# Gate sums of a product-key expert layer as two products of rounded operands, with their factors built on VectorE

## The diff under test

- The gate is split on VectorE into a rounded part and its rest (`gate_parts`), and `hot2` becomes two tiles of rounded numbers, `hot2_hi` and `hot2_lo`: VectorE makes each by one operation, (difference equal to 0) times gate part. TensorE takes two fp32r products for each token in place of one in fp32. ScalarE's Square and Relus go.
- GpSimd still makes the difference, into one buffer. It also makes the first half of each tile's rest all through this stage; VectorE makes the second.
- ScalarE copies the sums of tiles to come into the activations; VectorE multiplies those that are done, as before.
- ScalarE's wait for the search comes before tile 46 in place of 43, and five groups go with six tiles in place of four with five.

```diff
@@ -31,7 +31,7 @@
 EPS = 1e-6
 NEG = -1e30
 LOWEST = -3.0e38
-U_BEFORE_EXP = 43
+U_BEFORE_EXP = 46
 U_BEFORE_TURN = U_BEFORE_EXP + 2
 U_BEFORE_HOT = U_BEFORE_EXP + 3
 GROUP = 4
...
@@ -104,7 +104,7 @@
 N_GROUPS = T // GROUP
 
 
-GROUP_AFTER = [U_BEFORE_HOT + 5 * g // 4 for g in range(N_GROUPS)]
+GROUP_AFTER = [U_BEFORE_HOT + 6 * g // 5 for g in range(N_GROUPS)]
 
 
 ADA_AFTER = [n for n in range(32) if n % 4 != 3] + [n for n in range(32, 76) if not 36 <= n < 40]
...
@@ -213,7 +213,8 @@
 
     acts = sb("acts", [NKEYS, T])
     keys = sb("keys", [2, P])
-    slotT = sb("slotT", [4, T])
+    slotT = sb("slotT", [3, T])
+    gate_parts = sb("gate_parts", [2, T], dt=F32R)
     with ExitStack() as four:
         top_v = sb("top_v", [2 * PEER_HEADS, TOPK], four)
         top_i = sb("top_i", [2 * PEER_HEADS, TOPK], four, U32)
...
@@ -226,8 +227,8 @@
         zsum = sb("zsum", [TT, PEER_HEADS], four)
         slot2 = sb("slot2", [TT, 3, SLOTS], four)
     with ExitStack() as five:
-        hot1 = [sb(f"hot1_{b}", [GROUP, NKEYS], five) for b in range(2)]
-        hot2 = [sb(f"hot2_{b}", [GROUP, NKEYS], five) for b in range(4)]
+        hot1, hot2_hi, hot2_lo = ([sb(f"{n}_{b}", [GROUP, NKEYS], five, F32R) for b in range(2)] for n in ("hot1", "hot2_hi", "hot2_lo"))
+        hot2_off = sb("hot2_off", [GROUP, NKEYS], five)
     g_hi, g_lo = sb("g_hi", [2, T], dt=F32R), sb("g_lo", [2, T], dt=F32R)
 
 
...
@@ -301,7 +302,10 @@
     def rest_at(j, n):
         if FIRST_U <= j < FIRST_U + U_BEFORE_TURN:
             return rest_by_gpsimd, 2 * (j - FIRST_U) + n + 1
-        return rest_by_vector, 2 * (j if j < FIRST_U else j - U_BEFORE_TURN) + n + 1
+        if FIRST_U <= j < FIRST_V:
+            beyond = j - FIRST_U - U_BEFORE_TURN
+            return (rest_by_vector, 2 * FIRST_U + beyond + 1) if n else (rest_by_gpsimd, 2 * U_BEFORE_TURN + beyond + 1)
+        return rest_by_vector, 2 * (j if j < FIRST_U else j - NKEYS) + (NKEYS - U_BEFORE_TURN if j >= FIRST_V else 0) + n + 1
 
     def used_at(j, n=1):
         return 2 * j + n + 1
...
@@ -865,13 +870,14 @@
         def gates_of(g):
             b = g % 4
             nc.tensor.wait_ge(hot1_made, g + 1)
-            nc.tensor.wait_ge(hot2_made, g + 1)
+            nc.tensor.wait_ge(hot2_made, 2 * g + 2)
             if g >= 4:
-                nc.tensor.wait_ge(hot_gated, 2 * (g - 3))
+                nc.tensor.wait_ge(hot_gated, g - 3)
             else:
-                nc.tensor.wait_ge(slots_ready, 2 * TT)
+                nc.tensor.wait_ge(slots_ready, 3 * TT)
             for n in range(GROUP):
-                step = mm(banks[4 + b][:, chunk(n)], hot2[b][:, n, :], hot1[g % 2][:, n, :], start=True, stop=True)
+                mm(banks[4 + b][:, chunk(n)], hot2_hi[g % 2][:, n, :], hot1[g % 2][:, n, :], start=True, stop=False)
+                step = mm(banks[4 + b][:, chunk(n)], hot2_lo[g % 2][:, n, :], hot1[g % 2][:, n, :], start=False, stop=True)
             step.then_inc(hot_summed, 1)
 
         nc.tensor.wait_ge(pq_copied, PEER_HEADS + RING + 1)
...
@@ -1273,15 +1279,11 @@
                 step = act(acts[:, n, gated:T], bank[:, gated:T], ACT.Gelu)
             step.then_inc(u_gelu, 1)
 
-        def hot_second(g):
-            b = g % 4
-            nc.scalar.wait_ge(hot2_diff, g + 1)
-            act(hot2[b][:, :, :], hot2[b][:, :, :], ACT.Square).then_inc(scalar_chain, 1)
-            nc.scalar.wait_ge(scalar_chain, chain())
-            for n in range(GROUP):
-                at = g * GROUP + n
-                step = act(hot2[b][:, n, :], hot2[b][:, n, :], ACT.Relu, scale=slotT[:, 3, at:at + 1], bias=slotT[:, 1, at:at + 1])
-            step.then_inc(hot2_made, 1)
+        def hot_copy(g):
+            ready, group = GROUP_AFTER[g] + 1, slice(g * GROUP, (g + 1) * GROUP)
+            gates_in = banks[4 + g % 4][:, :].rearrange("p (n e) -> p e n", n=GROUP)
+            nc.scalar.wait_ge(hot_summed, g + 1)
+            nc.scalar.copy(acts[:, ready:NKEYS, group], gates_in[:, ready:NKEYS, :]).then_inc(hot_copied, 1)
 
         load_table(ACT.Gelu)
         round_tile(FIRST_U + 1)
...
@@ -1297,10 +1299,10 @@
                 act(flat, flat, ACT.Exp).then_inc(best_exp, 1)
                 load_table(ACT.Gelu)
             round_tile(FIRST_U + n + 1)
-            if n + 1 in GROUP_AFTER:
-                hot_second(group_after(n + 1))
+            if n - 1 in GROUP_AFTER:
+                hot_copy(group_after(n - 1))
             if n == NKEYS - 1:
-                nc.scalar.wait_ge(hot_gated, 2 * N_GROUPS)
+                nc.scalar.wait_ge(hot_gated, N_GROUPS)
                 nc.scalar.copy(g_hi[:, 0, :], acts[:, 0, :]).then_inc(g_rounded, 1)
             u_gelu_of(n)
         load_table(ACT.Sqrt)
...
@@ -1897,12 +1899,14 @@
         for t in range(TT):
             tt(slot2[:, t, 1, :].rearrange("p (h k) -> p h k", h=PEER_HEADS), best2[:, t, :, :],
                zsum[:, t, :].unsqueeze(2).to_broadcast([P, PEER_HEADS, TOPK]), ALU.mult).then_inc(gates2_ready, 1)
-        rest_tile(FIRST_U + U_BEFORE_TURN)
+        rest_half(FIRST_U + U_BEFORE_TURN, 1)
         for t in range(TT):
             nc.vector.wait_ge(slots_turned, t + 1)
             turned = banks[4 + t][:, 0:3 * P].rearrange("p (n k) -> p n k", n=3)
-            nc.vector.tensor_copy(slotT[:, 0:3, chunk(t)], turned).then_inc(slots_ready, 1)
-            ts(slotT[:, 3, chunk(t)], turned[:, 1, :], -1.0, None, ALU.mult).then_inc(slots_ready, 1)
+            nc.vector.tensor_copy(gate_parts[:, 0, chunk(t)], turned[:, 1, :]).then_inc(slots_ready, 1)
+            nc.vector.tensor_copy(slotT[:, :, chunk(t)], turned).then_inc(slots_ready, 1)
+            nc.vector.wait_ge(slots_ready, 3 * t + 2)
+            tt(gate_parts[:, 1, chunk(t)], slotT[:, 1, chunk(t)], gate_parts[:, 0, chunk(t)], ALU.subtract).then_inc(slots_ready, 1)
 
         def hot_first(g):
             if g >= 2:
...
@@ -1911,29 +1915,42 @@
             tt(hot1[g % 2][:, :, :], iota.unsqueeze(1).to_broadcast([P, GROUP, NKEYS]),
                first.unsqueeze(2).to_broadcast([P, GROUP, NKEYS]), ALU.is_equal).then_inc(hot1_made, 1)
 
+        def hot_second(g):
+            if g >= 2:
+                nc.vector.wait_ge(hot_summed, g - 1)
+            nc.vector.wait_ge(hot2_diff, g + 1)
+            for hot2, gates_in in ((hot2_hi, gate_parts[:, 0, :]), (hot2_lo, gate_parts[:, 1, :])):
+                gate = gates_in[:, g * GROUP:(g + 1) * GROUP]
+                stt(hot2[g % 2][:, :, :], hot2_off[:, :, :], 0.0, gate.unsqueeze(2).to_broadcast([P, GROUP, NKEYS]),
+                    ALU.is_equal, ALU.mult).then_inc(hot2_made, 1)
+
         def multiply_gates(g):
             ready, group = GROUP_AFTER[g] + 1, slice(g * GROUP, (g + 1) * GROUP)
             gates_in = banks[4 + g % 4][:, :].rearrange("p (n e) -> p e n", n=GROUP)
-            nc.vector.wait_ge(hot_summed, g + 1)
-            nc.vector.tensor_copy(acts[:, ready:NKEYS, group], gates_in[:, ready:NKEYS, :]).then_inc(hot_gated, 1)
             nc.vector.wait_ge(u_gelu, ready)
+            nc.vector.wait_ge(hot_copied, g + 1)
             done = acts[:, 0:ready, group]
             tt(done, gates_in[:, 0:ready, :], done, ALU.mult).then_inc(hot_gated, 1)
 
         def multiply_tile(n):
             gated = gated_tokens(n)
             nc.vector.wait_ge(u_gelu, n + 1)
-            nc.vector.wait_ge(hot_gated, 2 * (gated // GROUP))
+            nc.vector.wait_ge(hot_copied, gated // GROUP)
             tt(acts[:, n, 0:gated], banks[n % RING][:, 0:gated], acts[:, n, 0:gated], ALU.mult).then_inc(u_gated, 1)
 
-        nc.vector.wait_ge(slots_ready, 2 * TT)
+        nc.vector.wait_ge(slots_ready, 3 * TT)
         hot_first(0)
+        hot_second(0)
         for n in range(U_BEFORE_TURN, NKEYS):
-            rest_tile(FIRST_U + n + 1)
+            if n + 1 < NKEYS:
+                rest_half(FIRST_U + n + 1, 1)
+            else:
+                rest_tile(FIRST_V)
             if n - 1 > U_BEFORE_HOT:
                 multiply_tile(n - 1)
             if n in GROUP_AFTER and group_after(n) + 1 < N_GROUPS:
                 hot_first(group_after(n) + 1)
+                hot_second(group_after(n) + 1)
             if n - 1 in GROUP_AFTER:
                 if n - 1 > U_BEFORE_HOT:
                     nc.vector.wait_ge(u_gated, n - 1 - U_BEFORE_HOT)
...
@@ -2001,26 +2018,31 @@
 
         nc.gpsimd.wait_ge(peer_h_rest, DC)
         nc.gpsimd.dma_start(keys[:, :, :], keys_d).then_inc(keys_loaded, 16)
-        def rest_tile(n):
+        def rest_half(n, part):
             j = FIRST_U + n
-            for part in range(2):
-                nc.gpsimd.wait_ge(tile_rounded, part_at(j, part))
-                tt(w_lo[:, j % 2, half(part)], ring[:, j % RING, half(part)], w_hi[:, j % 2, half(part)],
-                   ALU.subtract).then_inc(rest_by_gpsimd, 1)
+            nc.gpsimd.wait_ge(tile_rounded, part_at(j, part))
```

(42 more changed lines are left out.)

## The program it belongs to

```python
def chunk(xc):
    ...
    s = jnp.einsum('chpk,pnk->chpn', q, sub_keys)
    sv, si = lax.top_k(s, K)
    cand = sv[:, :, 0, :, None] + sv[:, :, 1, None, :]
    ...
    top_v, top_pos = lax.top_k(cand, K)
    eid = jnp.take_along_axis(cand_id, top_pos, axis=-1)
    gate = jax.nn.softmax(top_v, axis=-1)
    u = expert_u[eid]
    act = gelu(jnp.einsum('cd,chkd->chk', xc, u))
    y = jnp.einsum('chk,chkd->cd', gate * act, expert_v[eid])
```

## Where the time went without the edit

| what | value |
|---|---|
| time, median of 3 runs | 1431.21 us (1428.57 to 1431.5) |
| profiled execution: time, span | 1433.62 us, 1432.3 us |
| busy: PE, DVE, ACT, POOL | 1354.5, 1006.8, 834.8, 211.2 us |
| chain that ended last: gate sums (L874) | 4% |
| rest of a weight half on GpSimd (L2008) x90 | median 1302 ns |
| difference on GpSimd (L2015) x64 | median 1042 ns |
| rest of a weight half on VectorE (L1336) x142, 1100 to 1300 us | mean 689 ns |
| PE instructions between 860 and 900 us, where PE is always busy | 342: one in 0.117 us |

### Profiler output for the unedited kernel

One profiled execution on the slowest core, in us unless ns is written; L12 is line 12 of the kernel. 1 busy time (PEld: TensorE's weight loads), 2 busy tenths in 40 slices (PEclk: granted clock), 3 DMA queues, 4 the chain that ended last, 5 costly groups with the idle time before them and its releaser, 6 DMA issues.

```text
span 1432.3 us, 24205 instructions
## 1 busy us (share of the span) xinstructions
PE 1354.5 (95%) x8988; PEld 1216.6 (85%) x8988; DVE 1006.8 (70%) x2028; ACT 834.8 (58%) x1865; POOL 211.2 (15%) x188
## 2 busy tenths in 40 slices
PE   4899979999998998999988999999999999999996
PEld 4666668999997887999988999999988888888885
DVE  4765756787786756479996777888866566666666
ACT  4635445875444445454447888888865555555554
POOL 0000001000000001079973222222200000000000
PEclk9999979999998989999998999999999999999998
DMA  6332115887994514545553444444455556656563
GB/s 231 121 101 74 59 34 183 280 286 262 332 317 189 172 45 138 188 141 174 178 174 105 147 148 148 147 148 148 148 176 179 180 186 190 191 186 186 188 190 119
DMA packets 68626, 243.04 MB, mean 170 GB/s; under 512 B 7740, under 2 KB 8060, under 8 KB 68060
## 3 DMA queue, kind: packets, MB, share of 16 engines
q1 hardware_dynamic: 67104, 235.44, 49.9%
q10 hardware_dynamic: 1068, 3.55, 0.7%
q0 software_dynamic: 336, 2.49, 0.5%
HBM read 240.40 MB, written 1.05 MB: 169 GB/s over the span
## 4 chain that ended last, share of the span: by engine, by line
PE 78%; DVE 16%; ACT 2%; issue 1%; DMA 1%; ACTq 0%; POOL 0%; DVEq 0%
PE bank L396 23%; PE bank L397 22%; PE bank L398 22%; PE bank L874 4%; DVE bank L1876 2%; DVE w_lo L1336 2%; PE bank L514 1%; DVE acts L1824 1%; PE bank L494 1%; PE bank L520 1%; DVE acts L1854 1%; ACT w_hi L945 1%; DMA ring<-in_tiles 1%; DVE bank L1880 1%; DVE slot L1884 1%
## 5 line engine op out<-in xcount | busy, mean ns | idle before, releaser
L1336 DVE TENSOR_TENSOR w_lo<-ring,w_hi 128x512 fp32r<-128x512 f32 x702 | 486.0, 731 | 191.9 <-ACT w_hi L945 178.7
L396 PE MATMUL bank<-h_hi,w_hi 128*128 128x256 f32 x1792 | 527.0, 294 | 27.5 <-POOL w_lo L2008 8.4
L397 PE MATMUL bank<-h_lo,w_hi 128*128 128x256 f32 x1792 | 512.1, 286 | 0.0
L398 PE MATMUL bank<-h_hi,w_lo 128*128 128x256 f32 x1792 | 511.7, 286 | 0.0
L945 ACT CAST w_hi<-ring 128x512 fp32r<-128x512 f32 x792 | 452.2, 617 | 62.1 <-PE bank L398 48.2
L396 PEld LDWEIGHTS bank<-h_hi,w_hi 128*128 128x128 f32 x1792 | 348.1, 194 | 41.6 <-issue 20.0
L397 PEld LDWEIGHTS bank<-h_lo,w_hi 128*128 128x128 f32 x1792 | 349.2, 195 | 1.3 <-issue 1.2
L398 PEld LDWEIGHTS bank<-h_hi,w_lo 128*128 128x128 f32 x1792 | 348.6, 195 | 0.0
L396 PE MATMUL bank<-w_hi,g_hi 128*128 128x512 f32 x512 | 203.1, 397 | 0.6 <-DVE w_lo L1336 0.4
L398 PE MATMUL bank<-w_hi,g_lo 128*128 128x512 f32 x512 | 202.5, 395 | 0.0
L397 PE MATMUL bank<-w_lo,g_hi 128*128 128x512 f32 x512 | 202.5, 395 | 0.0
(11 more groups left out here) (313 smaller groups left out, 1490.1 us busy)
## 6 DMA issues: line engine op xcount, KB each, us to landing
ring<-in_tiles SPq DMA_DIRECT2D x140, 512.0 KB, 3.9
ring<-in_experts_u SPq DMA_DIRECT2D x128, 512.0 KB, 3.5
ring<-in_experts_v SPq DMA_DIRECT2D x128, 512.0 KB, 4.2
ada_w<-in_w_ada SPq DMA_DIRECT2D x64, 384.0 KB, 4.6
att<-in_att POOLq DMA_DIRECT2D x1, 2048.0 KB, 10.2
const<-in_const ACTq DMA_DIRECT2D x1, 1280.0 KB, 13.2
xT<-in_x SPq DMA_DIRECT2D x1, 1024.0 KB, 6.3
const<-in_const ACTq DMA_DIRECT2D x2, 512.0 KB, 10.8
```

Source lines behind the costliest of these rows:

```text
L396: mm(out, weight[0], moving[0], start=start, stop=False, skip_group_check=skip)
L397: mm(out, weight[0], moving[1], start=False, stop=False, skip_group_check=skip)
L398: return mm(out, weight[1], moving[0], start=False, stop=stop, skip_group_check=skip)
L1336: tt(w_lo[:, j % 2, half(n)], ring[:, j % RING, half(n)], w_hi[:, j % 2, half(n)], ALU.subtract).then_inc(rest_by_vector, 1)
```

## Forecast, written ahead of the run

TensorE bound the gate stage before; after the change, VectorE's and GpSimd's added times would, at about 4.5 us a tile. 1431 + 69 - 10 = 1490 us, range 1450 to 1520, slower with 0.86.

## Measured

Slower: a run takes 2.5% more time than it did.

The changed kernel takes 1465.91 us (median of 4 runs, 1459.79 to 1467.48) beside 1429.89 us for the kernel before in the same set of runs: ratio 1.0253, 95% interval 1.0208 to 1.0297. It is slower by about 36 us. The profiled spans, 1466.2 and 1432.3 us, differ by 33.9 us.

The account below looks back on a forecast made before the run.

Parts of the forecast that it names:

- VectorE's and GpSimd's times add, 4.5 us a tile: Gate stage: GpSimd 2.17 us plus VectorE 2.4, about 4.5 a tile against TensorE's 3.3 to 3.6; 77 tiles, +69 us.
- about -10 us for the hole before the gate stage: Before the gate stage: waiting for the search three tiles later removes the 8.4 us TensorE hole and following half clock.
- The premise that the rounded products make the gate sums cheaper on TensorE: Gate sums on TensorE: two rounded products replace full fp32, bringing TensorE to 3.3 us a tile from about 3.6.
- second sum: Gate stage: if 128-column rounded products run no faster than fp32, TensorE needs 4.4 us a tile; outcome much the same.
- The prediction's strongest rival: Gate stage: broadcast-factor comparisons overlap GpSimd, TensorE binds at 3.3 us a tile, about 1397 us; chance of faster 0.12.

## Looking back

### Why the prediction was right in direction and too high by 24 us

The main cause of the slower time: while GpSimd works on a tile of 512 elements, VectorE's comparisons and rests stand still (one that begins under GpSimd's work ends 0.55 us after it, however long it had to wait), and the change gives both engines more of that work at once. In the gate stage VectorE's rest of a half takes 1.297 us in place of 0.689 undisturbed, and its comparison, five in six tiles, 1.372 in place of 0.694: 1.17 us of waiting in each tile, where the kernel before had 2 x (0.859 - 0.689) = 0.34. The stage goes from 3.60 to 4.16 us a tile, now paced by VectorE and GpSimd in place of TensorE. With GpSimd's rests left out the changed kernel took 1425.4 us (a single execution); with a subtraction of the same size put in their place that no engine reads or waits for, 1460.8, and VectorE had no gap (39.93 us of 40); the changed kernel takes 1465.9. "GPSIMD Engine Reference" of the Trainium skill, section "Key points", says that GpSimd shares its SBUF interfaces with VectorE and that they contend where a VectorE instruction has two SBUF inputs; the trace agrees, a comparison with two such inputs taking 686 ns undisturbed and 1537 beside GpSimd's work.

- Step "VectorE's and GpSimd's times add, 4.5 us a tile": the mechanism held, the size was off. Measured are 4.16 us, and 75 tiles at +0.56 are +41.6 us where +69 was forecast (77 tiles at +0.9). VectorE's lengths in the trace overlap: `hot_hi` begins at 905.42 us and `hot_lo` at 906.03, so one such operation costs about 0.60 us in a row and not 0.69. GpSimd's 2.17 us a tile (a rest half of 1.30 and 5/6 of a difference of 1.04) and VectorE's 3.5 operations at 0.60 are 4.3 us. What lies between 4.3 and 4.16 was not separated. The sum counts too little, for it leaves out VectorE's multiplications that read PSUM (0.40 and 0.17 us from start to start in the changed kernel's timeline, about 0.5 us a tile). It also counts too much, for GpSimd's work runs in part beside these, which keep their usual length, and its rest takes 0.43 us longer beside one of VectorE's, not 0.60. That the sum comes so near is in part luck.
- Step "about -10 us for the hole before the gate stage": measured -7.4 us with the later search alone, and -7.7 us between the two traces. The hole did not go whole: with the later search alone TensorE is busy 17.12 us of the 20 between 740 and 760, so 2.9 of the 8.4 us remain. The half clock after it did go there (granted clock 1.00 from 740 to 780 us); in the changed kernel a low clock came again, a mean of 0.91 between 760 and 780 us, after TensorE had waited anew (busy 18.05 of 20).
- The premise that the rounded products make the gate sums cheaper on TensorE fell; the prediction held it open and gave a second sum for it. Two fp32r products of 128 columns take as long as one in fp32. From the last product of a tile to the first of the next, around the four tokens of a group, it takes 0.93 us before and 0.96 us after, from start to start.

The timeline of TensorE in the kernel before, then in the changed one:

```profile
861.78 0.28 PE L398 MATMUL bank<-h_hi,w_lo 128*128 128x256 f32 x1
861.90 1.05 PE L874 MATMUL bank<-hot 128*128 128x128 f32 x8
862.71 0.36 PE L396 MATMUL bank<-h_hi,w_hi 128*128 128x256 f32 x1
```
```profile
900.34 0.28 PE L402 MATMUL bank<-h_lo,w_hi 128*128 128x256 f32 x1
900.46 0.28 PE L403 MATMUL bank<-h_hi,w_lo 128*128 128x256 f32 x1
900.58 0.22 PE L879 MATMUL bank<-hot,hot_hi 128*128 128x128 f32 x1
900.63 0.28 PE L880 MATMUL bank<-hot,hot_lo 128*128 128x128 f32 x1
900.75 0.27 PE L879 MATMUL bank<-hot,hot_hi 128*128 128x128 f32 x1
900.86 0.28 PE L880 MATMUL bank<-hot,hot_lo 128*128 128x128 f32 x1
...
901.30 0.28 PE L880 MATMUL bank<-hot,hot_lo 128*128 128x128 f32 x1
901.42 0.33 PE L401 MATMUL bank<-h_hi,w_hi 128*128 128x256 f32 x1
```

Eight records before, eight after, about 0.11 us apart. Where TensorE sets the pace, the stage takes 3.63 us a tile with the fp32 product and 3.62 with the two rounded ones. So with GpSimd's rests left out the changed kernel (1425.4 us) is where the later search alone brings the kernel before (1424.4 us): the new sums gave TensorE nothing. Nor do rounded products of 128 columns take as long as fp32 ones each, as the prediction's second sum had it (1.8 us a group, 4.4 us a tile on TensorE); that this sum too ended near 4.5 us is a coincidence.
- The prediction's strongest rival, that the new operations with a broadcast factor overlap with GpSimd, falls too: with two buffers for GpSimd's differences in place of one (1458.9 us) they meet, and `hot_hi` grows from 679 to 1125 ns. In the changed kernel they kept their length only because GpSimd stood waiting for the second of them, for 112.7 us between 780 and 1060.
- Which part is at fault: mostly the two together. GpSimd's halves on top of the later search, with the factors left on ScalarE, showed no cost (1424.4 us with them, 1424.4 without, in different sets of runs). The factors on VectorE with all rests there too took 1441.8 us, so against 1424.4 they cost some 17 us alone: VectorE was then busy all the time, still with 0.49 us of waiting for the differences in each tile. Together they take 1465.9, some 41 us above the later search alone.

One wait in the changed kernel misleads: TensorE waits 30.0 us for GpSimd's rests between 780 and 1060 us. With the unread subtraction in place of those rests it had no rest of GpSimd's to wait for, and the time was 1460.8 us all the same.

### What to carry to other kernels

Before work goes to an engine because it is idle, add up what the two engines do that cannot run side by side, by intervals between starts and not by lengths, and compare the sum with the pace of the engine that binds. Such a sum is a guide and no more: it gave 4.3 us a tile where 4.16 was measured, and with all rests on VectorE 3.6 where 3.83 was. A stretched operation costs nothing as long as its engine has room: with GpSimd's halves alone the same stretching was free, and VectorE still had 0.5 us a tile left. And to tell "held up" from "late", give the suspect work whose result nobody needs.

### What was not expected of the hardware

Between starts, two fp32r products of 128 x 128 with 128 columns take 0.22 us together (900.75 and 900.86 in the timeline above are two of them), as one fp32 product of the same shape does, which stands in the trace as two records 0.11 us apart. An fp32r product of 256 columns takes 0.12 us alone (900.34 to 900.46): 0.11 us for 128 columns and 0.12 for 256, so halving the columns saved almost nothing. What sets the 0.11 us of a 128-column product was not tried.

In these runs GpSimd held up VectorE only in operations whose two inputs both lie in SBUF: VectorE's multiplications that read one from PSUM kept their length (128x416: 0.58 us in the kernel before, in the changed one, and with the unread subtraction).
